# In one decoder step on one core, `tr` issues ordinary fp32 products with a unit matrix instead of TensorE transposes

## The chip, the cores and the metric

One Trainium2 chip, one of its cores. The metric is the device time of one execution in microseconds (us), the median of several runs; one further execution was taken with the hardware profiler. Engines are named as in the profile: PE is TensorE's products, PEld its loads of the stationary operand, DVE is VectorE, ACT ScalarE, POOL GpSimd, SP SyncE.

## The reference

One layer of a hybrid decoder runs over a prompt of 512 tokens and over 8 decoding sequences of 4 new tokens with 2048 past tokens each, all in fp32, with model width 1024:

```
z   = x @ W_in                                   # 3360 columns
mix = [NSA(z_nsa) ; mLSTM(z_mlstm)]
h   = LayerNorm(ALPHA * x + mix @ W_out)
y   = LayerNorm(ALPHA * h + PEER(h))
```

NSA is attention with 8 query heads of size 64 on 2 key/value heads, in three branches: blocks of 32 keys compressed by a small MLP, selected blocks of 64 keys, and a sliding window of 512. PEER is a layer of 16384 one-neuron experts. Each token takes 128 of them (8 retrieval heads, the best 16 of each). Every expert has a row u and a row v of 1024 numbers, and the layer returns the sum of v rows weighted by gelu(x . u) and a softmax of the scores.

## The kernel before, in words

Tokens lie in five tiles: four prompt tiles of 128 tokens and one tile of the 32 sample tokens. The work goes through three stages.

1. Up to about 354 us: the in-projection and the mLSTM. It is written in other functions and uses no `tr`.
2. From 354 us to 597 us, the front. PE first brings q and the keys into the layout with the head dimension on the partitions (`sample_q`, `q_fill`, `k_fill`). Then comes attention for the prompt tiles t=0 and t=1: 64 (branch, tile, head) units are listed in `PU`, and the first 32 of them run here as a software pipeline over `st`. In each step of it PE does the score product of unit `st`, the transposes of the probabilities of unit `st-3` (`p_fill`: one 128x128 block at t=0, two at t=1), and the product with the values of unit `st-4`. DVE adds the causal mask and takes the row maximum (L1698 to L1700), ACT does the exponential (L1384). Behind it follow the compression of the prompt's keys and values (`transpose_chunk`, the MLP's products, `hidden_transposed`), attention over the compressed blocks (`pc_fill`), the out-projection, the PEER queries and scores of two tiles, and DVE's retrieval of tile 0.
3. From 597 us to the end, the loop over 136 "halves" of 4 expert slots (128 halves for the prompt tiles, 8 for the sample). In each, POOL issues four indirect DMAs for u rows (L787) and four for v rows (L799), 128 rows of 4 KB each, into a ring of two halves. DVE multiplies the u rows with x and sums (L2038). The v rows are summed partly on DVE (L2056), partly on PE as products with a diagonal matrix that ACT writes (L1652). POOL may load v rows over old ones when PE or DVE has summed those (`s_free`, `s_vf`), and u rows when DVE has done the dots (`s_dot`).

All the other work of the layer is cut into pieces and put between the halves by written-out lists (`AFTER` for the pieces, `R_AFTER` for retrievals): attention of tiles 2 and 3 in the early halves, 16 steps of compression of the sample's cache in the middle (each 16 blocks through `transpose_chunk`, then 32 products with 254 moving columns), the sample's attention after that (`wk_fill`, `sk_fill`, `spread`). On PE a piece stands in front of the half's `half_rows`.

`tr` is a helper of `rest_tensor`; all of its instructions carry line 833. `fill` gives one of two PSUM banks (6 and 7) in turn to a group of `tr` calls; ACT copies the bank out (`drain`, L1356), and the second next `fill` waits for that copy. The stationary operand is the block to be transposed, and the moving operand is a piece of the unit matrix `ident`. The transposes of L1001 (`fill8`), which prepare the projections, call `te.transpose` themselves. `mm` (L821) is the helper for products.

Of the kernel before, what the change touches and what calls it, by code (L numbers as in the profile page):

```python
# [125 lines left out]
def program(nc, i, o):  # L126

    ctx = ExitStack()
    with ctx:
# [88 lines left out]
        def C(name, parts=P):  # L218
            at, n = CL[name]
            return consts[0:parts, at:at + n]  # L220

        ident = C("ident")
# [594 lines left out]
        def rest_tensor(pe_eng):  # L817
            te = nc.tensor

            def mm(out, l, r, start=True, stop=True):  # L820
                return te.matmul(out, l, r, start=start, stop=stop)  # L821
# [8 lines left out]
                return n + 1  # L830

            def tr(out, in_, parts=P):
                return te.transpose(out, in_, ident[0:parts, 0:parts])  # L833

            pe_eng.wait_ge(s_rope, TILES)
            pe_eng.wait_ge(s_ce, MH)
# [1 line left out]
            def sample_q(bank):  # L838
                for g in range(NG):
                    tr(bank[:, g * NS:(g + 1) * NS], zq[PT][0:NS, g * P:(g + 1) * P], NS)  # L840
                for k, c in enumerate((256, 512)):
                    last = tr(bank[:, 128 + k * NS:128 + (k + 1) * NS], zkv_s[0:NS, c:c + 128], NS)
                return last
            fill(sample_q)
            for t in range(PT):
                def q_fill(bank):
                    for g in range(NG):
                        last = tr(bank[:, g * P:(g + 1) * P], zq[t][:, g * P:(g + 1) * P])
                    return last

                def k_fill(bank):
                    for k, c in enumerate((256, 512)):
                        last = tr(bank[:, k * P:(k + 1) * P], zkv[t][:, c:c + 128])
                    return last
                fill(q_fill)
                fill(k_fill)
# [1796 lines left out]
```

## Time and profile before

| | |
|---|---|
| median of 3 runs | 2257.89 us (2250.63 to 2264.49) |
| the profiled execution's own time | 2268.16 us |
| its span, first to last instruction | 2266.3 us |
| mean granted TensorE clock over the span | 0.861 of 2.4 GHz |
| PE busy | 1741.9 us, 77%, 6362 instructions |
| PEld busy | 1007.2 us, 44% |
| DVE busy | 1590.2 us, 70% |
| POOL busy | 1259.6 us, 56% |
| ACT busy | 464.2 us, 20% |
| DMA | 698.11 MB, mean 308 GB/s |

Busy shares are means over stages with different limits, so the stages have to be read one by one. The granted clock has two levels, 1.00 (2.4 GHz) and 0.50 (1.2 GHz); values between them are means over a stretch that holds both. About 2 us of the execution's own time lie outside of the span.

### The profile page before, as it was taken

The numbers are of one execution on the slowest core, as the hardware profiler recorded it, in microseconds if no ns is written. First come the engines' busy times: TensorE is split into PE (matmuls) and PEld (weight loads), VectorE is DVE, ScalarE is ACT, GpSimd is POOL, SyncE is SP. The second block draws the span as 40 slices with busy tenths as digits, with TensorE's granted clock in tenths as the row PEclk, the third lists the DMA queues.
The fourth block names the chain that finished last, engine by engine and source line by source line (L and its number), as shares of the span: only waits on it lengthen the run. The fifth ranks groups of instructions, "written<-read, shape, count | busy, mean of one in ns | idle before, by whom it ended". The sixth has DMA issues, their size and how long they took to land.

```text
span 2266.3 us, 19909 instructions
## 1 busy us (share of the span) xinstructions
PE 1741.9 (77%) x6362; PEld 1007.2 (44%) x6362; DVE 1590.2 (70%) x3267; ACT 464.2 (20%) x1080; POOL 1259.6 (56%) x1129
## 2 busy tenths in 40 slices
PE   7999779989388886585878797889867675476554
PEld 4434356659244443233645575667624333122210
DVE  2330476226798898587689998987778797468875
ACT  1110112211153352121111211121124150011010
POOL 0000000000377778777767877877767777667775
PEclk9999866579698997797989999989979798797777
DMA  4102527034499999999999999999999999999997
GB/s 137 75 37 97 39 7 266 1 149 167 139 383 386 380 370 327 399 389 401 395 406 410 362 364 405 373 372 410 410 406 397 410 411 410 414 375 411 371 392 270
DMA packets 201431, 698.11 MB, mean 308 GB/s; under 512 B 37680, under 2 KB 49648, under 8 KB 192816
## 3 DMA queue, kind: packets, MB, share of 16 engines
q0 software_dynamic: 161504, 604.58, 69.0%
q1 hardware_dynamic: 39824, 92.27, 12.4%
q8 instruction: 51, 0.84, 0.2%
q14 instruction: 52, 0.43, 0.1%
HBM read 690.38 MB, written 10.55 MB: 309 GB/s over the span
## 4 chain that ended last, share of the span: by engine, by line
POOL 28%; PE 19%; DVE 17%; DMA 12%; issue 10%; ACT 1%; POOLq 0%; DVEq 0%; ACTq 0%
PE bank L821 16%; POOL arena L787 14%; POOL arena L799 12%; DMA arena<-in_uv,arena 11%; DVE arena L2038 5%; DVE arena L2056 2%; PE bank L2127 2%; PE bank L833 2%; DVE arena L1788 2%; DVE arena L1785 1%; POOL arena L766 1%; DVE arena L1830 1%; DVE arena L1828 1%; DVE arena L1831 1%; DMA arena<-in_kwin 1%
## 5 line engine op out<-in xcount | busy, mean ns | idle before, releaser
L821 PE MATMUL bank<-arena 128*128 128x254 f32 (+13 forms) x4570 | 1322.4, 448 | 435.4 <-DMA arena<-in_uv,arena 285.6
L821 PEld LDWEIGHTS bank<-arena 128*128 128x128 f32 (+5 forms) x4570 | 754.4, 193 | 959.6 <-issue 666.2
L787 POOL DMA_INDIRECT arena<-in_uv,arena x544 | 621.1, 1142 | 407.7 <-DVE arena L1846 207.3
L2038 DVE CUSTOM_DVE_ANT_0 arena<-arena 128x1024 f32<-128x1024 f32 x544 | 649.6, 1226 | 233.8 <-DMA arena<-in_uv,arena 226.5
L799 POOL DMA_INDIRECT arena<-in_uv,arena x544 | 597.8, 1099 | 184.0 <-issue 157.6
L2056 DVE SCALAR_TENSOR_TENSOR arena<-arena 128x1024 f32<-128x1024 f32 x274 | 352.0, 1285 | 37.4 <-DMA arena<-in_uv,arena 27.5
L2127 PE MATMUL bank<-arena 128*128 128x512 f32 (+9 forms) x950 | 307.3, 484 | 37.5 <-DMA arena<-in_w_in 13.9
L1652 ACT ACTIVATE arena<-arena 128x128 f32<-128x128 f32 (+1 forms) x265 | 90.9, 389 | 846.2 <-DVE arena L2048 846.0
L2127 PEld LDWEIGHTS bank<-arena 128*128 128x128 f32 (+3 forms) x950 | 158.0, 202 | 186.2 <-issue 160.3
L752 POOL DMA_DIRECT2D arena<-out_p_kc x2 | 1.4, 686 | 385.1 <-DMA out_s_C<-arena 385.1
L1356 ACT ACTIVATE arena<-bank 128x512 f32<-128x512 f32 (+6 forms) x230 | 110.5, 518 | 221.4 <-PE bank L833 183.5
L833 PE MATMUL bank<-arena 128*128 128x128 f32 (+2 forms) x736 | 119.8, 302 | 36.6 <-ACT arena L1356 17.8
L833 PEld LDWEIGHTS bank<-arena 128*128 128x128 f32 (+2 forms) x736 | 88.9, 155 | 90.5 <-issue 32.2
L2434 DVE TENSOR_TENSOR arena<-arena 128x256 f32<-128x256 f32 (+3 forms) x10 | 3.9, 391 | 110.6 <-ACT arena L2262 110.3
L1785 DVE MAX8 arena<-arena 128x8 f32<-128x128 f32 (+1 forms) x204 | 58.8, 330 | 22.7 <-ACT arena L1476 19.3
L1788 DVE FIND_INDEX8 arena<-arena 128x8 uint32<-128x128 f32 (+1 forms) x204 | 66.2, 331 | 0.0
L1658 ACT ACT_TABLE_LOAD x35 | 44.9, 1283 | 0.6
L2038 DVE DVE_READ_ACCUMULATOR2_ANT arena<- 128x1 f32 x544 | 44.5, 82 | 0.0
L2341 DVE TENSOR_SCALAR arena<-arena 128x512 f32<-128x512 f32 x8 | 4.4, 548 | 55.1 <-ACT arena L2236 55.1
L1767 DVE SCALAR_TENSOR_TENSOR arena<-arena,bank 128x512 f32<-128x512 f32 (+1 forms) x20 | 12.8, 681 | 42.2 <-PE bank L821 42.1
L1416 ACT ACTIVATE arena<-bank,arena 128x254 f32<-128x254 f32 x32 | 15.0, 468 | 109.8 <-PE bank L821 109.8
L1790 DVE MATCH_REPLACE8 arena<-arena 128x128 f32<-128x128 f32 (+1 forms) x102 | 32.8, 321 | 0.0
(237 smaller groups left out, 745.1 us busy)
## 6 DMA issues: line engine op xcount, KB each, us to landing
arena<-in_w_pq SPq DMA_DIRECT2D x10, 2048.0 KB, 10.4
arena<-in_uv,arena POOLq DMA_INDIRECT x1088, 8.6
arena<-in_w_in SPq DMA_DIRECT2D x6, 2048.0 KB, 7.8
arena<-in_w_out SPq DMA_DIRECT2D x6, 2048.0 KB, 11.5
arena<-in_w SPq DMA_DIRECT2D x4, 2048.0 KB, 11.7
arena<-in_w_pq SPq DMA_DIRECT2D x8, 1024.0 KB, 18.9
arena<-in_subk SPq DMA_DIRECT2D x3, 1024.0 KB, 9.1
arena<-in_xT SPq DMA_DIRECT2D x1, 2176.0 KB, 8.1
```

The lines of the kernel that those rows point to most:

```text
L787: nc.gpsimd.indirect_dma_start(uv[buf(h, r)][:, 0:D], None, half_rows, bass.IndirectOffsetOnAxis(eidx_u[:, t, s0 + r:s0 + r + 1], 0))\
L799: nc.gpsimd.indirect_dma_start(uv[buf(h, r)][:, D:2 * D], None, half_rows, bass.IndirectOffsetOnAxis(eidx_u[:, t, s0 + r:s0 + r + 1], 0), ...
L821: return te.matmul(out, l, r, start=start, stop=stop)
L833: return te.transpose(out, in_, ident[0:parts, 0:parts])
L1356: sc.activation(dst, src_of(PB[6 + n % 2]), ACT.Copy).then_inc(s_te, 1)
L1652: sc.activation(diag[b][:, 0:M], idm, ACT.Copy, scale=w8[:, b:b + 1]).then_inc(s_dg, 1)
L1658: sc.activation(gel[:, h4], dots[:, h4], ACT.Gelu).then_inc(s_gl, 1)
L1785: last = ve.max(vals[0:R, g, 8 * k:8 * k + 8], src[g])
L1788: last = ve.max_index(idx[0:R, g, 8 * k:8 * k + 8], vals[0:R, g, 8 * k:8 * k + 8], src[g])
L2038: last = ve.tensor_tensor_reduce(out=uv[b][:, 0:D], in0=uv[b][:, 0:D], in1=x_sb[:, t, :], scale=1.0, scalar=0.0, op0=ALU.mult, op1=ALU.add ...
L2056: last = ve.scalar_tensor_tensor(acc_v, uv[b][:, D:2 * D], w8[:, b:b + 1], acc_v, ALU.mult, ALU.add)
L2127: return te.matmul(out, l, r, start=start, stop=stop)
```

## The change

The helper `tr` no longer asks PE for a transpose. It calls `mm`, with the same stationary operand (the block) and the same piece of the unit matrix as moving operand, so that the block's transpose is computed as an fp32 product. Every caller of `tr` is touched: `sample_q`, `q_fill`, `k_fill`, `p_fill`, `transpose_chunk`, `hidden_transposed`, `pc_fill`, `wk_fill`, `sk_fill`, `spread`, the importance transposes and the sample's `q_fill`. The transposes of the in-projection stage and those of `fill8` stay as they are.

```diff
             def tr(out, in_, parts=P):
-                return te.transpose(out, in_, ident[0:parts, 0:parts])
+                return mm(out, in_, ident[0:parts, 0:parts])
```

## Rows read from the trace of the kernel before

**Rows 1.** The page, part 2: DMA share in 40 slices.
```profile
DMA  4102527034499999999999999999999999999997
```

**Rows 2.** Windows: length, busy us (x) of PE, PEld, DVE, ACT, POOL; clock, DMA, GB/s.
```profile
372.70:431.00 58.30, 58.25 (x196) 41.92 (x196) 28.55 (x102) 23.22 (x94) 2.64 (x4) 0.51 0.32 102
...
597.00:2253.00 1656.00, 1213.78 (x4245) 684.14 (x4246) 1332.72 (x2488) 357.55 (x813) 1256.03 (x1120) 0.87 1.00 388
...
1190.00:1660.00 470.00, 397.49 (x1658) 288.21 (x1657) 413.08 (x788) 82.39 (x202) 370.87 (x325) 0.93 1.00 389
```

**Rows 3.** Windows of line 833 alone, front and loop.
```profile
354.50:597.00 242.50, 32.21 (x130) 18.47 (x130) 0.77 0.33 124
597.00:2266.30 1669.30, 87.58 (x606) 70.45 (x606) 0.87 0.99 385
```

**Rows 4.** Groups by form on PE: busy us, mean ns, idle before.
```profile
L821 PE MATMUL bank<-arena 128*128 128x254 f32 x1024 | 228.0, 379 | 0.7 <-ACT arena L1356 0.7
```

**Rows 5.** Chain that ended last, 340 to 570 us: start, us, what.
```profile
357.85 4.68 DVE arena L2555 x4
...
362.56 0.57 DVE arena L2561
...
376.11 0.41 PE bank L833
376.52 1.04 PE bank L821 x4
...
398.80 0.62 PE bank L833 x2
399.42 1.90 PE bank L821 x6
...
434.31 2.04 PE bank L833 x16
...
465.08 3.71 PE bank L833 x16
468.80 7.02 PE bank L821 x32
...
512.15 14.56 PE bank L821 x128
526.71 0.87 PE bank L1001 x8
```

**Rows 6.** PE's timeline at the start of the front: start, us, what.
```profile
354.59 1.89 PE L833 MATMUL bank<-arena 32*128 32x32 f32 x10
356.82 2.03 PE L833 MATMUL bank<-arena 128*128 128x128 f32 x8 [0.33 <-ACT arena L1356]
...
361.63 0.82 PE L821 MATMUL bank<-arena 128*128 128x387 f32 x2
```

**Rows 7.** Windows of 4 us, PE alone: PE busy (x), clock, DMA.
```profile
356.00:360.00 4.00, 3.40 (x15) 0.50 0.51 183
360.00:364.00 4.00, 3.67 (x17) 0.93 0.94 392
...
372.00:376.00 4.00, 3.25 (x13) 0.78 0.95 403
...
440.00:444.00 4.00, 4.00 (x15) 0.69 0.00 0
...
464.00:468.00 4.00, 2.92 (x14) 0.50 1.01 434
```

**Rows 8.** DVE's timeline in the attention stretch, two units in turn.
```profile
375.52 0.30 DVE L1698 TENSOR_TENSOR bank<-bank,arena 128x128 f32<-128x128 f32 x1
...
376.37 0.30 DVE L1698 TENSOR_TENSOR bank<-bank,arena 128x128 f32<-128x128 f32 x1
```

**Rows 9.** Waits of POOL, 597 to 2266 us: total us, times, longest.
```profile
POOL arena L799 <- PE bank L821: 26.4, 27, 6.5
```

**Rows 10.** The same view, 1190 to 1650 us alone.
```profile
POOL arena L799 <- PE bank L821: 0.3, 1, 0.3
```

## The prediction

> **What bounds the kernel now.** I read the page's slices first: DMA is nearly idle in places up to slice 10 and full from slice 11 on [rows 1]. So the kernel has two regimes, and the windows by stage say what sets each [rows 2]. From 597 us on the DMA share is 1.00 at 388 GB/s while PE is busy for 1214 of 1656 us: the loop runs at the pace of its expert rows, and PE counts there only where POOL waits for it, which the waits of POOL put at 26.4 us in 27 pieces [rows 9]. The front is the other case: in the attention stretch from 372.7 to 431 us PE is busy for 58.25 of 58.3 us, DVE for 28.6, ACT for 23.2, DMA for a third, and the chain that ended last steps from one PE piece to the next [rows 2, 5]. There PE is the bound, and at a mean clock of 0.51, so nearly all of it at 1.2 GHz.
>
> The clock in rows: it was 0.50 at 356 to 360 us and rose at about 360.6 (0.93 over the next 4 us), when PE had done nothing but transposes since 354.6. It fell at about 374.2 (0.78 over 372 to 376), where PE had stood waiting for the first maxima and exponentials of the attention units. It rose again at about 442.5, six us into the MLP's dense products, and was low again at 464 [rows 6, 7].
>
> **The change part by part.** Line 833 has 130 instructions in the front and 606 in the loop [rows 3], one for each call of `tr`. A product is two instructions: 16 steps of 32 products with 254 columns are 512 calls, and 1024 stand in the trace [rows 4]. So 736 transposes become 1472 instructions, each with its own load.
>
> What one costs. At 2.4 GHz eight transposes of 128x128 take 0.87 us, 0.109 each, and 128 product instructions of the same size 14.56 us, 0.114 each [rows 5]: a block goes from 0.109 to 0.228, plus 0.12 us. At 1.2 GHz 16 transposes take 3.71 us, 0.232 each; no product with 128 moving columns stands there, but 32 with 64 columns take 7.02, 0.219 each, so a second instruction costs 0.22 to 0.24. I take 0.232, the row with the 128 columns.
>
> Now the front in order, at the clock of before.
>
> 1. `sample_q`, `q_fill`, `k_fill` (354.6 to 361.6 us). Before, 10 transposes take 1.89 us, so 6 small ones about 1.1, and the 24 large ones run from then to 361.63, where the sample's C products begin [rows 6]. Doubled at 1.2 GHz up to 360.6 and at 2.4 GHz behind it: the six small ones end at 356.8; until 360.6 there are 3.8 us for 8 blocks at 0.464; the other 16 take 3.6 us at 0.228, to about 364.2. The first C product comes 2.6 us late. Its cover is DVE, busy with L2555 from 357.85 to 362.53; then L2561 follows at once [rows 5], and the first C product had 0.8 us of PE time, so it was ready at most 0.1 to 0.4 us early. Plus 2.2 us.
> 2. `p_fill`, t=0: 16 blocks. The pitch of a unit is 0.41 + 1.04 = 1.45 us, all PE [rows 5]; 14 blocks at 0.232 and two at 0.12 add 3.5 us.
> 3. `p_fill`, t=1: 32 blocks, pitch 0.62 + 1.90 = 2.52 us. 32 x 0.232 = 7.4 us. DVE needs 0.85 us between two units at t=0 [rows 8], so it stays off the path.
> 4. Chunk transposes: 16 of 32 rows take 2.04 us [rows 5], so plus 2.0; the second 16 run at the upper clock, at half of that, plus 1.0. The four of `hidden_transposed`: plus 0.3.
> 5. `pc_fill`, 16 blocks at 1.2 GHz: plus 3.7 us; DVE is done before it, and the next products wait for it [rows 5].
>
> Sum of the front: 2.2 + 3.5 + 7.4 + 3.3 + 3.7 = 20.1 us. Nothing behind absorbs it: the loop can't begin before the PEER scores and the retrieval of tile 0 at the end of this chain.
>
> The loop. 606 blocks at 0.12 are 73 us of PE time, of which the bounds are nothing and all of it. PE idles for 440 of 1656 us, mostly waiting for rows, and in the tightest stretch, 1190 to 1660, for 72 of 470 [rows 2], where 16 steps add 16 x 16 x 0.12 = 31 us. PE falls behind by 1.9 us per step and catches up in the next wait; POOL feels it only where it waits for PE already, and part of that again is hidden by transfers that are still queued. I take 2 us, near the lower end, because that row (26.4 us, most of it from halves with no `tr` piece) is the nearest to what PE can pass on; a gain is bounded by the same 26.4 us and I see no reason for one.
>
> Total 22 us. Against the profiled execution: 2268.2 + 22 = 2290. That execution is 10.3 us above the median, so the same 1.0% gives 2257.9 + 22 = 2280 us.
>
> **A rule against the rows.** By the Trainium skill, "TensorE: Matmul & The Clock Gate", Part 4, transpose mode does not count as PE work for the clock, so that it stays down; products would then raise it. The rise at 360.6 us behind transposes alone speaks against it; 16 transposes in a row at 465 us, at 31 stationary columns, left the clock at 0.50, which speaks neither way.
>
> **The rivals.**
>
> A, faster: the clock stays at 2.4 GHz through the attention stretch. The place is the entry at 371 to 375 us. PE got to the upper level there and lost it when it waited for the first units; with longer pieces and a start some 2 us later it may not fall, and from then on PE has more to do per unit. For it speaks that the upper level was kept in many stretches of the loop with idle gaps (0.93 over 1190 to 1660); against it that PE was busy for 58.25 of 58.3 us after the fall and never rose again, and the waits of the entry are not changed by the edit. Price: at 2.4 GHz a unit at t=0 takes half of PE's 1.45 plus 0.12, 0.85 to 0.95 us, close to DVE's 0.85; one at t=1 half of 2.52 plus 0.24, 1.5 to 1.6. Sixteen of each: 14.5 + 25 = 39.5 instead of 58.3 minus about 1, a gain of 18; the first MLP products at the upper clock instead of partly at the lower, 3 more. The other terms stay (2.2 + 3.3 + 3.7 - 1 for chunk transposes + 2 = 10). Minus 11 to minus 14: about 2245 us. By the skill's rule above this is where the change would end. It decides at the entry: the clock of 374 to 380 us tells. It may also hold for a part only, with a time between.
>
> B, much slower: PE becomes the bound of the loop between 1190 and 1660 us. If its 72 us of idle there can't be used to catch up, because they come ahead of the pieces, 31 us are added: 2258 + 20 + 31 = 2309. Against it speaks that POOL waits for PE for 0.3 us in that whole stretch [rows 10], so that its releases come early now by a margin that no row prices, and 1.9 us per step would first have to use up.
>
> C, nothing: the second instruction hides in PE's pipeline behind the neighbouring loads, or the product is not split in two as the others are. 2258, give or take 8. Against it: dense products do pay twice, row by row.
>
> **How the numbers follow.** Forecast 0.62, A whole or in part 0.23, B 0.08, C 0.07. The forecast's own range is 2272 to 2292: the front between 16 and 24 us (0.22 to 0.24 per instruction, the first term between 0.5 and 3, the instants of the clock shifted), the loop between 0 and 8. The range for 8 in 10 reaches from A's end to the top of the forecast's: 2243 to 2293. A measurement of this kernel tells about 1% from nothing, 22.6 us, and the forecast stands right at that bound: half of it and all of B make slower by over 1% 0.42; the other half, C and most of A, which is 0.6% faster, make within 1% 0.50; the rest of A is 0.08.
>
> **What would show it.** Line 833 gone, and line 821 with 1472 instructions more. The chain's pitch of a unit at 1.68 us for t=0 and 2.98 for t=1, and a clock of 0.50 from 375 to past 442, confirm the main term; pitches of 0.9 and 1.6 and a clock of 1.00 are A. C products from 364 us, chunk transposes of 4.1 us, `pc_fill` of 7.4 confirm the smaller ones. The loop's length, 1656 us before, should grow by less than 8; more, with POOL waiting for PE between 1190 and 1660, is B. The prediction would be most wrong if the entry into the attention stretch keeps its clock.

## The result, and the profile after

The changed kernel takes 2296.12 us (median of 4 runs, 2283.56 to 2301.06); the kernel before, beside it, 2261.19 (4 runs). The ratio is 1.0143, 95% interval 1.0112 to 1.0174. A second set (E5 below) gave 2291.94 (6 runs) against 2265.77 (25 runs): 1.0121, 1.0096 to 1.0146. The ratio is not the quotient of the two medians, which is 1.0154; the same holds for the ratios below. A run over 1.5% above the fastest of its kernel counts as slow and is left out of the ratio, which here concerns five runs of E7 alone. The forecast was 2280, range 2243 to 2293: right in sign, too small, and the first median lies above the range.

The profiled execution after took 2294.48 us. First the page's busy times:

```profile
PE 1820.9 (79%) x7098; PEld 1102.4 (48%) x7098; DVE 1589.7 (69%) x3267; ACT 469.1 (20%) x1080; POOL 1267.8 (55%) x1129
```

PE has 736 instructions more than before, as worked out, and line 833 is gone. The other engines have the same counts as before.

The chain that ended last, after (start, us, what), answers to [rows 5]:

```profile
350.33 9.38 PE bank L821 x44
...
372.88 68.94 PE bank L821 x240
...
445.08 4.94 PE bank L821 x32
```

Blocks and products now carry one line, so the chain merges them. PE's work in the attention stretch is one piece of 68.94 us without a wait; the first chunk's narrow blocks take 4.94 us where 16 transposes took 2.04.

Windows after, PE alone (length, busy (x), clock, DMA, GB/s), answer to [rows 2, 7]:

```profile
374.00:376.00 2.00, 2.00 (x13) 0.92 1.05 452
376.00:440.00 64.00, 64.00 (x213) 0.50 0.23 68
```

The clock fell at about 375.7, as it had at 374.2 before, and stayed at the lower level (1.2 GHz) to the end of the window, at 440 us. Rival A did not come.

To place the time I took, from the traces, the start of the first instruction of each stretch; the differences are in the table, in us. E2 to E8 are experiments told below. The stretch of the PV products (probabilities times values) also holds the eight transposes and the wait in front of the projection. Added is what the prediction put on a stretch.

| stretch | before | after | E5 | E2 | E3 | E8 | E6 | added |
|---|---|---|---|---|---|---|---|---|
| sample_q, q_fill, k_fill | 7.0 | 11.6 | 11.1 | 7.7 | 9.6 | 9.6 | 11.5 | 2.2 |
| C products | 11.1 | 11.1 | 11.1 | 11.4 | 11.1 | 12.2 | 12.3 | 0 |
| attention stretch, to chunk 0 | 61.6 | 72.2 | 73.7 | 60.7 | 70.4 | 62.0 | 43.1 | 10.9 |
| chunk 0 blocks | 2.5 | 5.4 | 7.5 | 2.5 | 4.1 | 7.5 | 7.5 | 2.0 |
| MLP 0 | 9.8 | 8.9 | 9.8 | 9.3 | 9.9 | 8.6 | 9.8 | 0 |
| chunk 1 blocks, hidden | 1.9 | 4.2 | 5.5 | 1.9 | 2.6 | 4.2 | 5.5 | 1.3 |
| MLP 1, to the scores | 9.0 | 10.9 | 11.2 | 9.0 | 10.8 | 10.9 | 11.2 | 0 |
| scores, to pc_fill | 7.7 | 6.9 | 6.9 | 8.2 | 6.9 | 6.9 | 6.9 | 0 |
| pc_fill | 3.6 | 5.3 | 5.0 | 3.6 | 5.0 | 3.5 | 5.0 | 3.7 |
| PV products, to the projection | 9.8 | 5.9 | 6.1 | 6.8 | 6.1 | 6.9 | 6.1 | 0 |
| projection, to the loop | 118.6 | 119.1 | 118.8 | 117.8 | 118.8 | 117.7 | 118.8 | 0 |
| front, sum | 242.5 | 261.4 | 266.7 | 238.7 | 255.3 | 250.0 | 237.7 | 20.1 |
| loop, to the end | 1669.3 | 1681.0 | 1666.8 | 1669.5 | 1670.1 | 1668.9 | 1666.9 | 2 |

Two things are to be seen. The columns before and E2 have the same instructions in the front and differ by 3.8 us: a profiled front is known to some 4 us only, by where the clock's rises fall. And the loop of the first profile after is 11 us longer than any other of the table; E5 has to say whether that belongs to the change. Its window (length, busy of PE, PEld, DVE, ACT, POOL, clock, DMA, GB/s):

```profile
611.67:2292.60 1680.93, 1281.93 (x4860) 763.11 (x4860) 1338.37 (x2497) 362.55 (x814) 1264.24 (x1120) 0.87 0.99 382
```

The stage ahead of the table, which no edit touches, gives way to the first block at 350.1 to 351.6 us in eight of the fourteen traces and at 354.6 to 355.3 in six. Before is one of the six and after one of the eight, so 4.3 us of the front's and the loop's growth do not show in the span.

### The profile page after: what moved, and what is told of

It is laid out like the page before. It is cut to its first block, busy times and chain, and to the rows that moved or that the text cites. A ratio compares the mean times of both kernels' runs of the same rounds, so it can differ in the third digit from the quotient of the medians.

```text
span 2292.6 us, 21381 instructions
## 1 busy us (share of the span) xinstructions
PE 1820.9 (79%) x7098; PEld 1102.4 (48%) x7098; DVE 1589.7 (69%) x3267; ACT 469.1 (20%) x1080; POOL 1267.8 (55%) x1129
## 3 DMA queue, kind: packets, MB, share of 16 engines
q1 hardware_dynamic: 39824, 92.27, 12.3%
## 4 chain that ended last, share of the span: by engine, by line
POOL 28%; PE 22%; DVE 17%; DMA 10%; issue 10%; ACT 1%; DVEq 0%; ACTq 0%; POOLq 0%
PE bank L821 20%; POOL arena L787 14%; POOL arena L799 13%; DMA arena<-in_uv,arena 9%; DVE arena L2038 5%; DVE arena L2056 2%; PE bank L2127 2%; DVE arena L1788 2%; DVE arena L1785 1%; POOL arena L766 1%; DVE arena L1790 1%; DVE arena L1828 1%; DVE arena L1830 1%; DVE arena L1831 1%; DMA arena<-in_kwin 1%
## 5 line engine op out<-in xcount | busy, mean ns | idle before, releaser
L821 PE MATMUL bank<-arena 128*128 128x128 f32 (+16 forms) x6042 | 1505.6, 411 | 418.9 <-DMA arena<-in_uv,arena 261.7
L821 PEld LDWEIGHTS bank<-arena 128*128 128x128 f32 (+8 forms) x6042 | 936.9, 194 | 981.0 <-issue 659.8
L2056 DVE SCALAR_TENSOR_TENSOR arena<-arena 128x1024 f32<-128x1024 f32 x274 | 352.1, 1285 | 39.1 <-DMA arena<-in_uv,arena 29.6
L2127 PE MATMUL bank<-arena 128*128 128x512 f32 (+9 forms) x950 | 302.6, 479 | 37.7 <-DMA arena<-in_w_in 14.3
L1356 ACT ACTIVATE arena<-bank 128x512 f32<-128x512 f32 (+6 forms) x230 | 115.7, 519 | 259.4 <-PE bank L821 225.1
L1698 DVE TENSOR_TENSOR bank<-bank,arena 128x128 f32<-128x128 f32 x32 | 9.6, 299 | 33.9 <-PE bank L821 33.6
L1658 ACT ACTIVATE arena<-arena 128x4 f32<-128x4 f32 x136 | 26.3, 193 | 11.4 <-DVE arena L2038 11.0
## 6 DMA issues: line engine op xcount, KB each, us to landing
arena<-in_w_out SPq DMA_DIRECT2D x6, 2048.0 KB, 11.4
```

Source lines behind the costliest of these rows:

```text
L1356: sc.activation(dst, src_of(PB[6 + n % 2]), ACT.Copy).then_inc(s_te, 1)
L1658: sc.activation(gel[:, h4], dots[:, h4], ACT.Gelu).then_inc(s_gl, 1)
L2056: last = ve.scalar_tensor_tensor(acc_v, uv[b][:, D:2 * D], w8[:, b:b + 1], acc_v, ALU.mult, ALU.add)
```

## The experiments

The theory after the first comparison: the cost is the PE time of the second instruction, paid in full in the front, where PE is the bound, and hardly in the loop. Rivals: the loop pays 11 us of it; a product costs more than a second instruction; the clock decides. Four kernels ran together at a time, each group beside the kernel before on one chip. All medians in us.

**E1, products in the front alone**

```diff
+            stage = ["front"]
...
+                if stage[0] == "front":
+                    return mm(out, in_, ident[0:parts, 0:parts])
                 return te.transpose(out, in_, ident[0:parts, 0:parts])
...
+            stage[0] = "loop"
             todo = pieces()
```

> Only the 130 blocks in front of the loop become products; the 606 of the loop stay transposes. If the cost of the front is the PE time of the second instruction, as in the prediction (20.1 us, and 18.9 us between the two traces once the 4.3 us by which the stage ahead ended earlier are taken out), and what the loop lost (some 12 us between the traces) comes from its own blocks, this kernel is 19 to 21 us slower than before, about 1.009. Rival: the loop loses its 12 us because it begins late or by chance of the transfers, not by its own blocks; then this kernel is as slow as the whole change, 32 us or 1.014.

Measured 2291.38 against 2265.45: 25.9 us, ratio 1.0108 (1.0089 to 1.0127). The median lies somewhat above the theory's 19 to 21, whose upper end the interval includes; it is not the 32 of the rival.

**E2, products in the loop alone** (the condition reads `"loop"`)

> The other half: transposes in front of the loop, products for the 606 blocks in the loop. By the prediction's own term it is 2 us slower (0 to 8); by the comparison of the two traces some 12 us, 1.005. If the loop's growth was not made by its blocks, nothing, 0 to 2 us. The loop's start, at 597 us before, should not move.

Measured 2264.89 (12 runs) against 2265.45: 1.0001 (0.9984 to 1.0018). Nothing. The windows of the loop, before and then E2, with the columns as above:

```profile
597.06:2266.30 1669.24, 1217.82 (x4254) 685.02 (x4254) 1338.84 (x2497) 357.84 (x814) 1256.03 (x1120) 0.87 0.99 385
...
590.20:2259.70 1669.50, 1271.63 (x4860) 759.03 (x4860) 1338.32 (x2497) 361.87 (x814) 1254.83 (x1120) 0.87 0.99 385
```

PE has 606 instructions more and, against the same stretch before (1217.8 us), 54 us more of busy time; the length is the 1669 us of before. All of it lies beside the expert rows. This ends rival B.

**E3, the same transpose twice**

```diff
+                te.transpose(out, in_, ident[0:parts, 0:parts])
                 return te.transpose(out, in_, ident[0:parts, 0:parts])
```

> Every call of the helper issues the same transpose two times into the same output, so PE gets a second instruction per block but no product. If the change costs PE time and nothing else, this kernel is as slow as the whole change, 30 to 35 us or 1.013 to 1.016, with the same pitch of a unit in the attention stretch (1.68 and 2.98 us). If a product costs something of its own (other clock, other reads or writes of its operands), this kernel differs from the whole change by 10 us or more.

Measured 2277.23 (5 runs, 2274.03 to 2277.93) against 2265.45: 1.0045 (1.0029 to 1.0060), 11.8 us. With as many PE instructions as the whole change it costs less than half of E1, which has products in the front alone. So "PE time of a second instruction, doubled" was not the whole. A thin unit (t=0) in PE's timeline (start, us, what):

```profile
376.49 1.25 PE L821 MATMUL bank<-arena 128*128 128x64 f32 x4
377.68 0.48 PE L833 MATMUL bank<-arena 128*128 128x128 f32 x1
377.95 0.42 PE L834 MATMUL bank<-arena 128*128 128x128 f32 x1
```

The second transpose adds the 0.21 us from 377.95 to 378.16, where the next product begins. For a full block that is nearly what the second product instruction adds: a unit's pitch is 1.67 and 2.94 us here (t=0 and t=1), 1.77 and 3.05 after, and the stretches take 70.4 against 72.2 and 73.7 us. The larger differences for their size stand where the blocks are narrow: 4.1 us against 5.4 and 7.5 at the first chunk, 2.6 against 4.2 and 5.5 at the second. At q and k, 9.6 against 11.6 and 11.1, the clock has a part too: it rose 5.4 us after the start of that stretch here, 8.4 and 6.6 there.

**E4, before, with useless products in the attention stretch**

```diff
+                if st < 3:
+                    mm(PB[6 + fills[0] % 2][:, 0:256], ident, zkv[0][:, 0:256])
...
                     def p_fill(bank):
+                        if t == 0:
+                            mm(bank[:, 0:P], ident, zkv[0][:, 0:P])
```

> Transposes as before, but in the attention stretch PE gets useless products: one with 256 moving columns behind each of the first three score products, and one with 128 in front of each transpose of the first 16 units (t=0). It asks what rival A was worth and why it didn't come: whether more PE work at the entry and in the thin units keeps the granted clock at 1.00 from 374 to 442 us. If it does, units fall from 1.45 to about 0.95 us and from 2.52 to about 1.35 us, and the kernel is some 20 to 26 us faster, 0.99. If the clock falls at the entry all the same, the 19 extra products cost 16 x 0.46 + 3 x 0.9 us less the second of waiting there, some 9 us.

Measured 2241.25 against 2265.45: 0.9876 (0.9856 to 0.9896), 24 us faster, with transposes and 19 products of no use. The attention stretch took 40.8 us at a clock of 1.00.

**E5, the change again** (no edit to the changed kernel)

> The changed kernel itself, beside three others on one chip. The front half alone cost 24.5 us and the loop half alone nothing, 24.5 together; the change as a whole stood at 32 to 35 us, and its profiled loop was 11 us longer than that of any other run. If the loop's growth belongs to the change, because both halves together do what neither does alone, this kernel is again some 33 us slower and its loop lasts 1680 us. If it was that run's, this kernel is about 24 us slower (1.0108) and its loop lasts 1669 to 1674 us.

Measured 2291.94 against 2265.77: 1.0121 (1.0096 to 1.0146). The chain, the clock at the entry, the loop, and one of POOL's waits in it:

```profile
377.35 70.48 PE bank L821 x240
451.08 7.02 PE bank L821 x32
```

```profile
376.50:380.50 4.00, 3.15 (x14) 2.54 (x14) 3.49 (x15) 2.34 (x12) 0.00 (x0) 0.79 0.99 349
380.50:445.00 64.50, 64.50 (x213) 48.89 (x212) 25.82 (x90) 19.70 (x81) 2.65 (x4) 0.50 0.22 64
...
621.86:2288.60 1666.74, 1280.36 (x4860) 764.31 (x4860) 1337.97 (x2497) 362.35 (x814) 1246.09 (x1120) 0.87 0.99 386
```

```profile
POOL arena L799 <- PE bank L821: 39.7, 34, 6.8
```

The loop lasts 1666.8 us, 2.5 less than before, although PE is busy for 62.5 us more in it and POOL waits for PE for 39.7 us instead of 26.4 [rows 9]. So the 11 us of the first profile do not come with the change each time. What made that one loop longer stays open: it moved its bytes at 382 GB/s, where E2 has 385 and E5 386, and POOL's wait for PE is 29.6 us in 26 pieces, 3.2 more than before. Profiled loops differ without any edit in them: with transposes in the loop as before they last from 1666.0 us (E7) to 1674.5 (E1) and 1675.7 (E12).

**E6, the change, with the three products at the entry alone** (the first part of E4's edit)

> The changed kernel with three useless products of 256 moving columns behind the first three score products of the attention stretch, where PE stands waiting for the first exponentials, and nothing in the units. Rival A said that the clock is decided at this entry, and that with products the thin units would hold it from then on. If so, the granted clock is 1.00 from 374 us on, the stretch takes about 40 to 43 us instead of 72 and the kernel is 2 to 8 us faster than before (0.997). If the units themselves let it fall, it is as slow as the change or 1 us slower.

Measured 2262.26 (12 runs) against 2265.77: 0.9989 (0.9974 to 1.0004). The stretch:

```profile
374.06:416.00 41.94, 40.88 (x249) 31.92 (x248) 28.34 (x100) 22.89 (x92) 2.64 (x4) 1.00 0.40 124
```

Three products where PE stood waiting, and the clock keeps the upper level (2.4 GHz) for all 32 units; the stretch takes 43.1 us instead of 73.7. All other stretches stay about as slow as in E5. Rival A's mechanism is real and its place is the entry; the change by itself didn't reach it. PE's wait there is 0.98 to 0.99 us long in the traces of before, the change and E5, and is gone in E4 and E6.

**E7, products for the 48 blocks of the units alone**

```diff
-                            last = tr(bank[:, k * P:(k + 1) * P], PX_u[u % 4][:, k * P:(k + 1) * P])
+                            last = mm(bank[:, k * P:(k + 1) * P], PX_u[u % 4][:, k * P:(k + 1) * P], ident)
```

> Products for the 48 blocks of the units' probabilities in the attention stretch alone, transposes everywhere else. The prediction's terms 2 and 3: 10.9 us, 1.0048, pitches of 1.68 and 2.98 us. If what was mis-sized lies in this stretch, 14 us or more.

The twelve runs are of two kinds: 2240.84 and 2247.04 us, at a mean clock of 0.872, and ten from 2268.16 to 2280.05, at 0.855 to 0.861. One median over both says little (2272.83), and so does the ratio, 0.9988 (0.9950 to 1.0026), which holds the two and the five lowest of the ten. All ten have a median of 2275.3, 9.5 us above the 2265.77 of before and near the 10.9 expected; the five lowest alone have 2271.4, 5.7 above. The profiled one is the lowest of the ten. Its stretch is 72.2 us, 10.6 more than before and 11.5 more than in E2, with pitches of 1.76 and 3.04 us. That the two fast ones kept the clock through the stretch is argued from their mean clock and the 30 us between the kinds, which is E6's gain; no trace of them was taken.

**E8, products for the 42 narrow blocks of the front alone**

```diff
+                if stage[0] == "front" and parts < P:
+                    return mm(out, in_, ident[0:parts, 0:parts])
```

> Products for the 42 narrow blocks of the front alone: 6 of the sample's queries and keys, 32 chunk blocks (32 rows by 32 columns) and 4 of the hidden layer (65 by 65). The prediction gave them one more instruction at the price of the first, 3.3 us and some tenths at the sample. The traces show 0.44 us at the lower clock for such a block as a product, against 0.11 to 0.13 as a transpose: by that the first 16 cost 5.0 us, the next 16 some 2.3 to 3.6, the hidden layer's 0.5, the sample's up to 1.9 of which a part lies beside VectorE: 8 to 11 us, 1.004. If the doubling was right and the rest is the clock, 3 to 4 us, 1.0016.

Measured 2274.80 (8 runs) against 2265.77: 1.0048 (1.0030 to 1.0066), 9.0 us, as the traces' prices had it (8 to 11) and well over the 3 to 4 of the doubling. The windows of the first chunk's 16 blocks, before and then here:

```profile
434.31:436.35 2.04, 2.03 (x16) 1.82 (x16) 0.00 (x0) 0.83 (x3) 0.00 (x0) 0.50 0.00 0
...
439.01:446.03 7.02, 7.00 (x32) 6.87 (x32) 0.00 (x0) 0.84 (x3) 0.00 (x0) 0.50 0.00 0
```

That is 0.219 us per instruction and 0.44 per block, against 2.04 / 16 = 0.13 as a transpose. Such a block has 32 rows and 128 columns, all of which are stationary; the 32 columns are those of the moving operand. The loads fill most of either window, and one takes 1.82 / 16 = 0.114 us for a transpose and 6.87 / 32 = 0.215 for a product instruction, for the same block at the same clock.

**E9, of these, 24 chunk blocks with a quarter of their stationary columns** (this leaves three quarters of those transposed chunks out of the computation)

```diff
+                                if stage[0] == "front" and quarter[0] >= 8:
+                                    last = mm(bank[0:ch, k * P:k * P + ch], rows_v[0:ch, kvh, 4 * q4 + k, 0:ch],
+                                              ident[0:ch, 0:ch])
```

> The narrow blocks of the front as products, as in the run of these alone, but from the ninth chunk block on (8 of the first 16 and all of the second 16) only 32 of the block's 128 columns are loaded as stationary operand, so that three quarters of these transposed chunks are left out of the computation. The moving operand stays 32 columns wide. If the price of a narrow product is set by its 128 stationary columns, these blocks fall from 0.44 us to 0.25 or less at the lower clock, the first chunk's stretch from 7.5 to about 6 us, the second's by 1 to 2 us, and the kernel costs 6 to 8 us instead of 10. If a product has a price of its own whatever its size, the blocks stay at 0.44 us and nothing moves.

Measured 2267.42 against 2262.30: 1.0028 (1.0007 to 1.0048), 5.1 us instead of 9.0. The intervals of E8 and E9 overlap, so the trace has to decide. The first chunk holds both kinds side by side, 16 instructions with 128 stationary columns and then 16 with 32, in windows:

```profile
436.80:440.30 3.50, 3.49 (x16) 3.46 (x16) 0.00 (x0) 0.28 (x1) 0.00 (x0) 0.50 0.00 0
440.30:441.40 1.10, 1.10 (x17) 0.94 (x16) 0.00 (x0) 0.56 (x2) 0.00 (x0) 0.50 0.00 0
```

At the same clock 0.219 us fall to 0.07. PEld is busy all through the first window (3.46 of 3.50 us). The price of a narrow product is that of its 128 stationary columns. The Trainium skill has this ("TensorE: Matmul & The Clock Gate", LDWEIGHTS (loading the stationary operand): a load's time goes by columns, not by rows), and the runs agree: 0.219 us with 128 columns and 0.07 with 32, both with 32 rows.

**E10, products for the other 40 blocks of the front alone** (24 of q_fill and k_fill, 16 of pc_fill; the condition reads `parts == P`, and `p_fill` calls `te.transpose` itself)

> Products for the remaining 40 blocks of the front alone: 24 of q_fill and k_fill and 16 of pc_fill. The prediction's terms for them: most of 2.2 and 3.7 us, together 5 to 6 us, 1.0025. By the traces q_fill and k_fill cost 1.5 to 2.5 us, and pc_fill as products lets the clock rise earlier, so that the PV products behind it take 3.8 us instead of 7.1 and give back what the fill cost: together 0 to 3 us, 1.0005.

Measured 2265.53 (12 runs) against 2262.30: 1.0017 (1.0000 to 1.0034), 3.2 us, between the two readings. Its `pc_fill` takes 5.5 us and the PV stretch behind it 5.9, where before had 9.8 and E2 6.8. E5 shows the same two stretches:

```profile
491.90:496.90 5.00, 4.98 (x32) 4.26 (x32) 0.83 (x2) 1.76 (x3) 0.00 (x0) 0.71 0.99 423
496.90:500.80 3.90, 3.82 (x34) 3.64 (x32) 1.66 (x4) 0.59 (x1) 0.00 (x0) 1.00 1.04 443
```

The clock rose inside `pc_fill`, and the PV products, 7.02 us before at the lower level [rows 5], take 3.8. In E2, where the clock rose just as they began, they take 4.0; the rest of what lies between 5.9 and 6.8 stands behind them.

E7, E8 and E10 part the front's 130 blocks between them. Their medians add up to 9.5 + 9.0 + 3.2 = 21.7 us (17.9 with E7's five lowest), against 25.9 for all at once in E1. E1, E8 and E10 are each known to some 4 us only, so what the difference is stays open.

**E11, before, with the three products at the entry alone**

> The kernel before, with its transposes, and the same three useless products at the entry as in the run with the changed kernel. If the entry alone decides the clock, it is 1.00 through the stretch and the kernel 20 to 26 us faster. If the thin units (t=0) with one transpose each have too little PE work to hold it, the clock falls within the first units, later than 374 us, and the kernel stands within 3 us of before. Then rival A needs both, the entry and the products in the units.

Measured 2244.23 (9 runs, 2233.16 to 2264.67) against 2262.30: 0.9930 (0.9898 to 0.9962). In its profile:

```profile
372.00:376.00 4.00, 4.00 (x26) 3.08 (x24) 3.52 (x15) 2.85 (x15) 0.00 (x0) 1.00 0.88 336
376.00:406.00 30.00, 28.99 (x169) 20.98 (x169) 23.75 (x82) 18.99 (x74) 2.64 (x4) 1.00 0.47 134
```

PE has no wait in the first 4 us, and the clock holds, with transposes in the units: 36.5 us for the stretch, the shortest of all. The median gain is 18 us, a little under the 20 to 26 expected. My guess that thin units need products was wrong in this execution. The spread of its runs, with mean clocks from 0.874 down to 0.858, suggests that the entry doesn't always hold; one trace was taken.

**E12, E4 with more useless products where PE waits behind the stretch**

```diff
+            def warm(times):
+                pe_eng.wait_ge(s_te, fills[0] - 1)
+                for _ in range(times):
+                    mm(PB[6 + fills[0] % 2][:, 0:P], ident, ident)
```

called with 8 in front of the chunks, 4 in front of the compressed scores and 16 in front of `pc_fill`.

> The kernel with useless products in the attention stretch, with more of them where PE waits behind it: 8 of 128 columns in front of the first chunk, 4 in front of the compressed scores, 16 in front of the compressed probabilities. If the lower clock from 415 to 422, 439 to 450 and 453 to 460 us is made by these waits, it stays up, the PV products take 3.8 instead of 7.1 us, and 5 to 8 us more are gained: 0.985 of before, against 0.988 without them. If the clock falls all the same, the added products cost 1 to 3 us.

Measured 2239.05 against 2262.30: 0.9901 (0.9874 to 0.9928). No step beyond E4: its front lasts 219.0 us, E4's 219.2. From the first chunk to the projection, E4 and then E12:

```profile
414.91:456.08 41.17, 34.64 (x204) 25.41 (x205) 8.59 (x24) 10.86 (x24) 0.00 (x0) 0.76 0.45 185
...
411.46:451.55 40.09, 37.31 (x245) 29.34 (x245) 8.59 (x24) 10.61 (x24) 0.00 (x0) 0.87 0.47 190
```

The clock of these later pieces was won in part, 0.87 instead of 0.76, and `pc_fill` takes 2.3 us instead of 3.6. But the scores' stretch, which holds most of the added products, takes 9.4 instead of 7.9, and the PV products take 4.2 in both. E4, E11 and E12 all beat both kernels, the one before by 0.7 to 1.2%.

## Why the prediction was right and wrong

**What bounds the kernel: right.** The loop goes at the pace of its rows: 606 blocks as products cost 54 to 64 us of PE's busy time in the three traces that have them (E2, E5, after) and no measurable time of the kernel (E2: 1.0001). The front is PE's: E1 has the cost of the whole change (25.9 us against 26.2 in E5).

**The price of a full block: right.** 0.12 and 0.232 us per added instruction carried terms 2 and 3: 10.9 us forecast; the traces give 10.6 (after) and 12.1 (E5), E7's runs 5.7 to 9.5. The pitch of a unit went from 1.45 to 1.77 us and from 2.52 to 3.05, where the forecast had 1.68 and 2.98.

**The price of a narrow block: wrong, and this is the step that failed.** Term 4 read "16 of 32 rows take 2.04 us [rows 5], so plus 2.0", a doubling of the transpose's own price. As a product such a block costs 0.44 us, not twice 0.13: two loads of 0.215 us in place of one of 0.114 (E8). Chunk blocks, the MLPs between them and the hidden layer came to 10.9 us in E5 (5.0 for the first chunk, 3.7 for the second with the hidden layer, 2.2 for the second MLP, which now runs partly at the lower clock) instead of 3.3; alone, with the sample's six, 9.0 (E8). The row that would have told it stood in [rows 5]: 32 products with 64 moving columns in 7.02 us, 0.219 each. I took it as the price of a full block, though only 64 columns move in it, and didn't ask why; the same answer, 128 stationary columns, held for the narrow ones (E9).

**Term 1, under-sized:** 2.2 us forecast, 4.1 to 4.5 measured. By E5's trace, 0.5 us of the error are the six narrow blocks: they take 2.7 us where I gave them 2.2 (I had put them at 1.1 us as transposes; they took 0.8). The 24 wide ones take 8.4 instead of 7.4, with 0.5 us of waits for ACT's copies and a clock that rose 6.6 us after the start instead of 6.0. DVE's L2555 ended where I said, but the cover of 0.4 us that I took off was not there: L2561 starts 0.9 us behind the first C product in E5, as it did before [rows 5, 6].

**Term 5, over-sized:** 3.7 us forecast. The fill itself grew by 1.4 to 1.7, because the clock rose inside it, and the PV products behind it got shorter by 3.6 to 3.8 against this execution of before, by 0.6 to 0.8 against E2. I held the clock where it was in one execution, though the edit changes PE's work just there.

**The sum of the front:** 20.1 us forecast; 18.9 between the first two traces, 24.2 from before to E5, 25.9 by E1's medians. From the forecast to E5 the errors are +7.6 (term 4), +1.9 (term 1), +1.2 (terms 2 and 3) and -6.0 (term 5), with -0.6 in the other stretches: the sum looks better than its parts.

**The loop's 2 us: right** within what E2 tells (0 plus or minus 4).

**The rest of the miss** can't be laid to a term: the three runs of before shown have a median of 2257.89, 25 later ones 2265.77, and the first set of the changed kernel stands 4 us above the second, with the one long loop in its profile. What made that loop long stays open; it is 5 us above the longest with transposes in the loop (E12).

**The rivals.** A was the right mechanism at the right place, with the price worked out: 18 us less than before for the stretch, 18.5 in E6 (61.6 to 43.1). Its total, 11 to 14 us less than before, was too low: E6 stands 3.5 less, with the errors of terms 4 and 1 in it. By their times it did not come in any of the ten runs of the whole change (2281.16 to 2301.06), two of which have a trace, but likely in two of the twelve of E7. The part of it that failed is "with longer pieces": products in the units are neither needed (E11) nor enough (E5); PE's wait for the first units is what has to go. B fell with E2, C with E1 and E8. The rule of the Trainium skill that I weighed ("TensorE: Matmul & The Clock Gate", Part 4) would have the products raise the clock; after the change it stood at 0.50 for 64 us of nothing but products with PE busy throughout, and E11 kept 1.00 with transposes, though products stand between them there. Why those 64 us did not bring the clock back stays open. In the chances, half of 0.62 and B's 0.08 make 0.39, not the 0.42 written.

## What to carry to other kernels

Price an fp32 product by its stationary columns as well as its moving ones, from a row with the same columns, and never by scaling the instruction that it replaces: narrow tiles show the difference. Where an engine's idle time covers an edit, as PE's did here in the loop, even 60 us of added busy time cost nothing; where it is the bound, look for the granted clock before looking at instruction counts. Three useless products in a one-microsecond wait were worth 18 us in the kernel before (E11) and 30 in the changed one (E6 against E5), where the edit itself cost 26.

## What the runs showed that I had not expected

A granted clock once kept was kept for 32 units, and once lost was not won back in 64 us with PE busy for every one of them (E5, E6): but for the three products at the entry, the same instructions take 73.7 or 43.1 us.

Narrow transposes do not pay the price of 128 stationary columns that products pay: at the lower clock a block of 32 rows takes 0.13 us, against 0.219 for one of its two product instructions, and its load 0.114 against 0.215. Why a transpose's load is the shorter one, no run shows.

The same front, instruction by instruction, varied by 3.8 us between two profiled executions (242.5 before, 238.7 in E2), 3.0 of it in the PV stretch, where the clock rose late in the one and early in the other. Terms of 2 to 3 us behind a change of clock can't be read from one trace.
